# Block inverse of the delta rule: 32x32 block turns on VectorE in place of the products of the turned inverse, and a last level of 32x32 corners

**Trace summary.** The page is one execution under the profiler, slowest core; times in us unless marked ns, Lnnn a source line. Parts: engine busy times, 40 slices in busy tenths (PEclk is TensorE's granted clock), DMA queues, the critical chain, the costliest instruction groups (busy, mean ns, idle before and its releaser), DMA issues.

```text
span 2440.9 us, 40493 instructions
## 1 busy us (share of the span) xinstructions
PE 2411.3 (99%) x18716; PEld 2210.0 (91%) x18716; DVE 1359.4 (56%) x1130; ACT 989.9 (41%) x936; POOL 192.0 (8%) x139
## 2 busy tenths in 40 slices
PE   8999999999999999999999999999999999999999
PEld 7999988998998998988789999877998999999897
DVE  5597666545444445455558567585554554555553
ACT  4643145443333333344453364265433333333332
POOL 0004120020120110120000002000000000000000
PEclk9999999999999999999999999999999999999999
DMA  7553046655656555665556644244554754755654
GB/s 222 169 156 88 21 156 226 194 185 205 186 194 199 183 206 187 193 226 188 180 153 193 191 139 141 76 155 144 179 190 156 241 185 163 231 182 178 215 160 138
DMA packets 334534, 425.44 MB, mean 174 GB/s; under 512 B 4186, under 2 KB 249358, under 8 KB 333982
## 3 DMA queue, kind: packets, MB, share of 16 engines
q1 hardware_dynamic: 333053, 418.55, 52.2%
q0 software_dynamic: 1136, 4.17, 0.5%
q10 hardware_dynamic: 176, 0.14, 0.0%
HBM read 420.75 MB, written 2.10 MB: 173 GB/s over the span
## 4 chain that ended last, share of the span: by engine, by line
PE 91%; DVE 5%; issue 2%; ACT 2%; DMA 0%; POOLq 0%; POOL 0%; DVEq 0%; ACTq 0%
PE PS L621 81%; PE PS L820 2%; PE PS L711 1%; DVE ring_r L1925 1%; PE PS L657 1%; PE PS L994 1%; PE PS L1274 0%; DVE ring_r L2195 0%; PE PS L1178 0%; ACT arena_r L1348 0%; PE PS L878 0%; PE PS L933 0%; PE PS L1102 0%; PE PS L925 0%; DMA arena<-in_attn_norm 0%
## 5 line engine op out<-in xcount | busy, mean ns | idle before, releaser
L621 PE MATMUL PS<-arena_r,arena_r 128*128 128x256 f32 (+1 forms) x6944 | 1544.1, 300 | 3.7 <-DVE ring_r L2195 1.4
L621 PEld LDWEIGHTS PS<-arena_r,arena_r 128*128 128x128 f32 x6944 | 1123.4, 188 | 60.3 <-issue 4.3
L1883 DVE TENSOR_TENSOR ring_r<-ring,arena_r 128x2048 fp32r<-128x2048 f32 x316 | 730.5, 2316 | 658.8 <-ACT arena_r L1348 658.8
L1348 ACT ACTIVATE arena_r<-ring 128x2048 fp32r<-128x2048 f32 (+1 forms) x394 | 691.6, 1761 | 976.2 <-PE PS L621 971.4
L621 PE MATMUL PS<-arena_r,ring_r 128*128 128x256 f32 x3072 | 852.2, 277 | 0.0
L621 PEld LDWEIGHTS PS<-arena_r,ring_r 128*128 128x128 f32 x3072 | 578.7, 188 | 0.0
L621 PE MATMUL PS<-ring_r,arena_r 128*128 128x512 f32 (+1 forms) x1504 | 539.0, 372 | 0.0
L621 PE MATMUL PS<-arena_r,actT_r 128*128 128x512 f32 (+1 forms) x1184 | 454.3, 384 | 0.0
L621 PEld LDWEIGHTS PS<-ring_r,arena_r 128*128 128x128 f32 x1504 | 275.9, 188 | 49.7 <-issue 1.4
L621 PEld LDWEIGHTS PS<-arena_r,actT_r 128*128 128x128 f32 x1184 | 222.3, 188 | 44.6
L621 PE MATMUL PS<-actT_r,arena_r 128*128 128x256 f32 (+1 forms) x656 | 184.5, 281 | 0.0
(11 more groups left out here) (336 smaller groups left out, 1443.5 us busy)
## 6 DMA issues: line engine op xcount, KB each, us to landing
ring<-in_w_ffn_up SPq DMA_DIRECT2D x32, 2048.0 KB, 9.3
ring<-in_w_ffn_down SPq DMA_DIRECT2D x32, 2048.0 KB, 8.0
ring<-in_w_in SPq DMA_DIRECT2D x22, 2048.0 KB, 8.0
ring<-in_w_gate SPq DMA_DIRECT2D x22, 2048.0 KB, 8.1
ring<-in_w_up SPq DMA_DIRECT2D x22, 2048.0 KB, 8.1
ring<-in_w_in SPq DMA_DIRECT2D x32, 1024.0 KB, 5.3
ring<-in_w_out SPq DMA_DIRECT2D x16, 2048.0 KB, 8.2
ring<-in_w_down SPq DMA_DIRECT2D x12, 2048.0 KB, 8.0
```

What stands on the lines that cost most here:

```text
L621: mm = pe.matmul(dst, r32(w, early), r32(x, early), start=first and q == 0, stop=last and q == 2)
L1348: return act.activation(dst, src, ACT.Copy, scale=scale)
L1883: v.tensor_tensor(r32(u), u, high_of(high_home(n, i, j)), ALU.subtract).then_inc(S["w_low"], counts(units, j))
```

**Old kernel.**

| what | us |
|---|---|
| time, median of 3 runs | 2443.51 (2441.5 to 2444.57) |
| span of the profiled execution | 2440.9 |
| TensorE (PE) busy | 2411.3, 99% of the span |
| VectorE (DVE) busy | 1359.4, 56% |
| ScalarE (ACT) busy | 989.9, 41% |
| share of PE in the chain that ended last | 91% |
| share of the line of the inverse's products (L820) in that chain | 2% |
| mean granted TensorE clock | 0.996 of full speed |

**Computes.**

```python
def wkv7_scan(r, decay, k, v, a_vec, b_vec):
...
    def step(S, inp):
        r_t, w_t, k_t, v_t, a_t, b_t = inp
        sa = jnp.einsum('bhij,bhj->bhi', S, a_t)
        S = S * w_t[:, :, None, :] + sa[..., None] * b_t[:, :, None, :] + v_t[..., None] * k_t[:, :, None, :]
        y = jnp.einsum('bhij,bhj->bhi', S, r_t)
        return S, y

    S0 = jnp.zeros((B, H, N, N), jnp.float32)
    _, y = lax.scan(step, S0, xs)
    return jnp.swapaxes(y, 0, 1)
```

**Patch.**

- The first plain inverse Di is no longer made by TensorE (DTi times the identity) and copied by ScalarE. VectorE turns DTi into it, block by block of 32x32 (block_turn), at a time when nothing lies outside the diagonal 32x32 blocks.
- In the four levels up to blocks of 32, TensorE makes F and the product that is added to Di, but no longer the one that is added to DTi. VectorE turns the new Di into DTi (block_turn_back).
- In the last level only the one 32x32 corner of each matrix that is not zero is made: F with 32 rows and 32 columns, and from it the corner of DTi. VectorE copies both out of PSUM and neither masks nor adds.
- The first pool half now stands ahead of the first level's F, and the others between F and the second product of a level. The last low part that VectorE makes between levels comes one level earlier.

```diff
--- before.py
+++ after.py
@@ -103,8 +103,8 @@
 SIGNALS = """
     w_used const_loaded zeroed rows_loaded norm_turned waup_loaded gup_loaded y_ready x_loaded sum_step
     out_stored w_low x_low rms_placed side_turned z_copied x1_low in_low head_sums wa_ready kk_squared head_acts
-    rkr_ready bk_ready bk_copied bk_turned ar_ready score_masked score_ready dt_ready d_turned d_ready d_added
-    dt_added f_ready f_masked df_ready dft_ready shifted v_turned v_placed at_placed s_placed0 s_placed1
+    rkr_ready bk_ready bk_copied bk_turned ar_ready score_masked score_ready dt_ready d_ready d_added
+    dt_turned f_ready f_masked df_ready corner_ready corner_placed shifted v_turned v_placed at_placed s_placed0 s_placed1
     zc_ready zc_copied u_ready u_placed0 u_placed1 s_ready pool_ready y_copied gate_copied yn_ready yn_turned
     ffn1_relu ffn1_low ptok_loaded side_copied pproj_loaded proj_ready groups_read half_used sw_loaded low_rank
     gw2_loaded silu_qk lb_in level_ready gsc_masked gsc_ready gv_turned gkv_copied gsc_summed gs_step o_copied
@@ -228,6 +228,10 @@
 
     LO, HI = slice(0, C), slice(C, P)
     HALF = [LO, HI]
+
+    B32 = C // 2
+    EARLIER = [slice(C * e, C * e + B32) for e in range(2)]
+    LATE = [slice(C * e + B32, C * e + C) for e in range(2)]
 
 
     ss, ms, sq, rs = (small[:, 2 * i:2 * i + 2] for i in range(4))
@@ -820,10 +824,6 @@
                         mm = pe.matmul(PS[h, bank, at:at + C], lhs(h, m, c, e), rhs(h, m, c, e), start=True, stop=True)
             return mm
 
-        for g in range(4):
-            pe.wait_ge(S["dt_ready"], g + 1)
-            pe.wait_ge(S["score_masked"], 2 * HM - 3 + g)
-            inverse_group(g, INV[g], lambda h, m, c, e: DTi[h, m, c, :], lambda h, m, c, e: eye64[h]).then_inc(S["d_turned"], 1)
         def turn_v(c):
 
             for m in range(HM):
@@ -832,33 +832,51 @@
                                    eye64[HALF[e]], start=True, stop=True)
             mm.then_inc(S["v_turned"], 1)
 
-        for lv in range(len(LEVELS)):
-            last = lv == len(LEVELS) - 1
-            pool_half(lv)
+        def corner_group(g, bank, rows, lhs, rhs):
+
+
+            for m in range(4 * g, 4 * g + 4):
+                for c in range(NCH):
+                    for e in range(2):
+                        at = (m % 4 * NCH + c) * B32
+                        mm = pe.matmul(PS[rows[e], bank, at:at + B32], lhs(m, c, e), rhs(m, c, e), start=True, stop=True)
+            return mm
+
+        pool_half(0)
+        for lv in range(len(LEVELS) - 1):
             for g in range(4):
                 if lv == 0:
+                    pe.wait_ge(S["score_masked"], 2 * HM - 3 + g)
                     pe.wait_ge(S["d_ready"], g + 1)
                 else:
                     pe.wait_ge(S["d_added"], 4 * (lv - 1) + g + 1)
-                    pe.wait_ge(S["dt_added"], 4 * (lv - 1) + g + 1)
                 inverse_group(g, INV[g], lambda h, m, c, e: G[h, m, e, c, 0:C], lambda h, m, c, e: Di[h, m, c, :])\
                     .then_inc(S["f_ready"], 1)
-            if last:
-                pe.wait_ge(S["shifted"], 3)
-                for c in range(2):
-                    turn_v(c)
+            pool_half(1 + lv)
             for g in range(4):
                 pe.wait_ge(S["f_masked"], 4 * lv + g + 1)
-                if not last:
-                    if g >= 2:
-                        pe.wait_ge(S["d_added"], 4 * lv + g - 1)
-                    inverse_group(g, 4 + g % 2, lambda h, m, c, e: DTi[h, m, c, :], lambda h, m, c, e: Fi[h, m, c, :])\
-                        .then_inc(S["df_ready"], 1)
-                inverse_group(g, INV[g], lambda h, m, c, e: Fi[h, m, c, :], lambda h, m, c, e: DTi[h, m, c, :])\
-                    .then_inc(S["dft_ready"], 1)
+                if lv:
+                    pe.wait_ge(S["dt_turned"], 4 * (lv - 1) + g + 1)
+                if g >= 2:
+                    pe.wait_ge(S["d_added"], 4 * lv + g - 1)
+                inverse_group(g, 4 + g % 2, lambda h, m, c, e: DTi[h, m, c, :], lambda h, m, c, e: Fi[h, m, c, :])\
+                    .then_inc(S["df_ready"], 1)
+
+        for g in range(2):
+            pe.wait_ge(S["d_added"], 4 * (len(LEVELS) - 2) + 2 * g + 2)
+            corner_group(g, INV[g], LATE, lambda m, c, e: G[EARLIER[e], m, e, c, B32:C],
+                         lambda m, c, e: Di[EARLIER[e], m, c, 0:B32]).then_inc(S["f_ready"], 1)
+        pe.wait_ge(S["shifted"], 3)
+        for c in range(2):
+            turn_v(c)
+        for g in range(2):
+            pe.wait_ge(S["dt_turned"], 4 * (len(LEVELS) - 2) + 2 * g + 2)
+            pe.wait_ge(S["f_masked"], 4 * (len(LEVELS) - 1) + 2 * g + 2)
+            corner_group(g, INV[2 + g], EARLIER, lambda m, c, e: Fi[LATE[e], m, c, 0:B32],
+                         lambda m, c, e: DTi[LATE[e], m, c, B32:C]).then_inc(S["corner_ready"], 1)
         pool_half(len(LEVELS))
 
-        pe.wait_ge(S["dt_added"], 4 * len(LEVELS))
+        pe.wait_ge(S["corner_placed"], 4)
         pe.wait_ge(S["v_placed"], 2)
         pe.wait_ge(S["at_placed"], 2)
 
@@ -1492,9 +1510,6 @@
         pool_in(0)
         high1(7, 2)
         pool_in(1)
-        for g in range(4):
-            act.wait_ge(S["d_turned"], g + 1)
-            copy(Di[:, 2 * g:2 * g + 2].rearrange("p m c j -> p (m c j)"), PS[:, INV[g], :]).then_inc(S["d_ready"], 1)
         def place_v(c):
             act.wait_ge(S["v_turned"], c + 1)
             for e in range(2):
@@ -1506,9 +1521,10 @@
         for q in range(2, 4):
             pool_in(q)
             high1(8, q - 2)
-        act.wait_ge(S["f_ready"], 4 * len(LEVELS))
+        act.wait_ge(S["f_ready"], 4 * (len(LEVELS) - 1) + 2)
         for e in range(2):
             copy(G[HALF[e], :, e, :, 0:C], AR[HALF[e], :, :, 0:C]).then_inc(S["at_placed"], 1)
+        act.wait_ge(S["dt_turned"], 4 * (len(LEVELS) - 1))
         place_v(0)
         place_v(1)
         pool_in(4)
@@ -2017,6 +2033,16 @@
         v.wait_ge(S["z_copied"], 7)
         shift(2, tmp1, 0, 4).then_inc(S["shifted"], 1)
         low1(7, 0)
+        def block_turn(g):
+
+            return v.transpose(Di[:, 2 * g:2 * g + 2].rearrange("p m c j -> p (m c j)"),
+                               DTi[:, 2 * g:2 * g + 2].rearrange("p m c j -> p (m c j)"))
+
+        def block_turn_back(g):
+
+            return v.transpose(DTi[:, 2 * g:2 * g + 2].rearrange("p m c j -> p (m c j)"),
+                               Di[:, 2 * g:2 * g + 2].rearrange("p m c j -> p (m c j)"))
+
         for g in range(2 * HM):
             m, e = g // 2, g % 2
             if g in (0, 2):
@@ -2024,6 +2050,9 @@
             v.wait_ge(S["score_ready"], g + 1)
             scores = PS[:, (g + 2) % 4, :].rearrange("p (c j) -> p c j", c=NCH)
             v.tensor_tensor(G[:, m, e], scores, over(tri, NCH), ALU.mult)
+            if g >= 10 and g % 2 == 0:
+                v.wait_ge(S["dt_ready"], g // 2 - 4)
+                block_turn(g // 2 - 5).then_inc(S["d_ready"], 1)
             v.tensor_tensor(DTi[HALF[e], m], scores[HALF[e], :, 0:C], over(con("level1")[HALF[e]], NCH), ALU.mult)\
                 .then_inc(S["score_masked"], 1)
             if e:
@@ -2035,9 +2064,9 @@
                 v.wait_ge(S["z_copied"], 8)
                 shift(2, tmp1, 4, 4).then_inc(S["shifted"], 1)
                 low1(7, 1)
+        v.wait_ge(S["dt_ready"], 4)
+        block_turn(3).then_inc(S["d_ready"], 1)
         low1(7, 2)
-
-        v.wait_ge(S["dt_ready"], 4)
 
         def eight(a, g):
             return a[:, 2 * g:2 * g + 2].rearrange("p m c j -> p (m c) j")
@@ -2045,22 +2074,47 @@
         def bank8(b):
             return PS[:, b, :].rearrange("p (q j) -> p q j", q=8)
 
+        def block_added(lv, g):
+            v.wait_ge(S["df_ready"], 4 * lv + g + 1)
+            v.tensor_tensor(eight(Di, g), bank8(4 + g % 2), eight(Di, g), ALU.add).then_inc(S["d_added"], 1)
+
+        def block_turned(lv, g):
+            v.wait_ge(S["d_added"], 4 * lv + g + 1)
+            block_turn_back(g).then_inc(S["dt_turned"], 1)
+
+        def corners(a, g, rows, columns):
+            return a[rows, 4 * g:4 * g + 4, :, columns].rearrange("p m c j -> p (m c) j")
+
+        def bank16(b, rows):
+            return PS[rows, b, :].rearrange("p (q j) -> p q j", q=16)
+
         v.wait_ge(S["bonus_done"], 1)
-        for lv in range(len(LEVELS)):
+        for lv in range(len(LEVELS) - 1):
             mask = con("levels")[:, lv * C:(lv + 1) * C]
             for g in range(4):
                 v.wait_ge(S["f_ready"], 4 * lv + g + 1)
                 v.tensor_tensor(eight(Fi, g), bank8(INV[g]), over(mask, 8), ALU.mult).then_inc(S["f_masked"], 1)
-            for g in range(4):
-                if lv < len(LEVELS) - 1:
-                    v.wait_ge(S["df_ready"], 4 * lv + g + 1)
-                    v.tensor_tensor(eight(Di, g), bank8(4 + g % 2), eight(Di, g), ALU.add).then_inc(S["d_added"], 1)
-                v.wait_ge(S["dft_ready"], 4 * lv + g + 1)
```

(22 more changed lines are left out.)

**Effect.** The kernel needs nearly the same time, 0.25% less.

| | before | after |
|---|---|---|
| time, median of 6 runs, us | 2444.64 (2441.5 to 2445.86) | 2437.9 (2432.83 to 2442.97) |
| span of the profiled execution, us | 2440.9 | 2435.6 |
| mean granted TensorE clock | 0.996 | 0.993 |

The ratio is 0.9975 (95% interval 0.9964 to 0.9987): faster, by about 6 us. The forecast was 2429 us, a gain of 14.3 us, and less than half of that came. The new kernel's times also spread over 10 us where the old one's six spread over 4; nine later ones of the old kernel, taken beside the experiments, spread over 6.

A forecast was written before the change was run, and what follows sets the result against it. The prediction took TensorE to bound the kernel: 22.8 us of products removed, less 6.5 us idle before the first pool half and 2 us of small waits, gave 14.3 us net, so 2429 us, range 2422 to 2438.

The forecast's parts named there:

- small waits: In the levels on TensorE and VectorE, with more around the corners: waits put at 2 us, given back from the gain.
- TensorE's full clock: Everything behind the change is TensorE's work at its full granted clock and should move earlier whole; no loss was priced.
- TensorE bounds the stretch, and its removed products come off the chain: From 217.94 us: the first turn's 3.88 us and one product in each of four levels, 15.1 us, leave the chain.
- The last level in 32x32 corners at half the price: Last level: if passes over 32 columns take half the time, 3.8 us of its 7.6 us go.
- A block turn costs as much as an ordinary VectorE operation: VectorE's block turns: no row prices one; estimated at the 0.69 us of a 128x512 operation.
- The slow turn that was feared: 32-bit block turns on VectorE: at 2.5 us each about 2460 us, at 1.3 us 2438 us; slower overall given 0.03.
- The first pool half starts late because of the low part behind the block turns: Before the first level: four block turns delay the low part to near 224.4 us, leaving TensorE 6.5 us idle.
- VectorE and TensorE are level, so waits appear in the levels: In the levels: both engines need 10.6 us a level, so small waits appear, 2 us with those around the corners.

**Why the prediction missed.**

**The main cause.** The change made the kernel only 6 us faster, where 14 us were forecast, above all because it also moved VectorE's low part of one weight tile from behind the fourth level's adds to a place ahead of the third level's. There its operand isn't ready: ScalarE's high part waits for a pool tile that TensorE finishes in that same level. VectorE stood for 4.4 us with ready adds behind it, TensorE idled 3.4 us, and then ran at half clock, so that 192 passes took 8.36 us instead of 5.82 us. That is 5.9 us in one level. With this one low part put back into the fourth level, the third took 11.4 us instead of 16.8 us.

**The step that failed** is the term for TensorE's waits in the levels, "small waits", 2 us. It came from comparing busy times, 10.6 us a level on TensorE and on VectorE, with one low part counted in each of three levels; it didn't follow a low part back to who makes its operand and when. In its place the runs showed 5.9 us for that one low part and 1.2 us of small waits. A second step failed with it: the forecast took TensorE's full clock for granted, and the pool half behind the first wait lost 1.95 us to half clock. In the profiles, 5.5 us of the 14.3 us came. Of the 8.8 us missing, 5.1 us are these waits (7.1 us less the 2 us allowed), 1.95 us the clock behind the first wait, and 1.7 us products that saved less than forecast.

**TensorE bounds the stretch, and its removed products come off the chain: right.** The first turn's 3.88 us are gone, and a level's products take 7.78 us instead of 11.35 us. That makes 3.88 + 4 x 3.57 = 18.2 us, where 19.0 us were forecast.

**The last level in 32x32 corners at half the price: nearly right.** Its 256 passes took 1.13 + 1.20 + 1.45 + 0.90 = 4.7 us, about 18 ns a pass beside 30 ns for 64x64, and before they took 7.6 us. The gain is 2.9 us and not 3.8 us.

**A block turn costs as much as an ordinary VectorE operation: right.** A turn of 128x512 32-bit elements took 691 ns, a mask of the same size 680 ns. The slow turn that was feared, 1.3 or 2.5 us each, was not seen. The Trainium skill, VectorE: DVE Perf Modes, section on the three transpose paths, says that this operation turns 32x32 blocks each for itself. The kernel fits that: it turns only while nothing lies outside the diagonal blocks, and makes the last level's corner by products.

**The first pool half starts late because of the low part behind the block turns: right in its place, short in its price.** It was expected at 224.4 us and began at 224.53 us. But TensorE had been idle for 5.4 us by then (6.5 us were forecast; the rest went to scores that came later), its granted clock stood at 0.50, and the pool half took 5.02 us instead of 3.07 us. The forecast had taken the full clock for granted. With the old first turn's products left in as filler the idle time was 1.5 us, the clock stayed at 1.00 and the pool half took 3.13 us.

**VectorE and TensorE are level, so waits appear in the levels: not seen where the operands were ready.** One run put the low part of the third level back into the fourth and made the one that the first pool half needs earlier, ahead of the last four score groups. In its levels TensorE waited 0.45 and 0.31 us, neither put down to VectorE, and the kernel took 2424.43 us beside 2443.73 us before (ratio 0.9921, 0.9906 to 0.9935). So with two places in VectorE's order mended the change is worth 19 us, and these two places kept two thirds of it back. With only the earlier one moved, ahead of the scores, it took 2428.3 us; with only the other put back, 2434.36 us.

**The sum from the profiles.** Taken off by fewer and smaller products: 18.2 + 2.9 = 21.1 us. Given back: 5.4 us idle and 1.95 us of clock at the first pool half, 3.4 us idle and 2.5 us of clock in the third level, and 1.16 us because the last scores came later (their products began at 214.88 us, before at 213.72 us; one block turn, 0.62 us, is ahead of them). That leaves 6.7 us. The scan's first product began at 290.71 us instead of 296.20 us, 5.5 us earlier, and the span fell by 5.3 us. The 1.2 us between are mostly small waits around the 32x32 products, 0.29, 0.43 and 0.35 us.

**What stays open** is what lets TensorE's clock fall, and so what a wait costs. A wait of 3.4 us in the third level was followed by half clock in the profile of the new kernel and of the one with filler, and by full clock in the profile of the one whose first low part alone had been moved ahead of the scores. With only the third level's low part put back, the clock fell behind waits of 0.29 and 0.96 us around 32x32 products; with both moved, waits of 0.56 and 0.96 us in the same place were followed by full clock. The clock's share is therefore not a fixed price. It is a likely reason for the spread of the new kernel's times: its fastest execution, 2432.83 us, had a mean granted clock of 0.995, its slowest, 2442.97 us, 0.992, and the other four, within 1.3 us of each other, 0.993. In which stretch these executions lost their clock is not on record.

**What to carry to other kernels.**

When an operation is moved earlier in an in-order engine's program, follow its operand to its producer: busy time that fits into the engine's load still blocks everything behind it if the operand comes late, and the products that seem to be freed were perhaps what covered another wait. Work taken from a TensorE that never rested can leave it idle, and then the idle time is paid once as such and often again at half clock, here in four of five profiled waits of 3.4 us and more. Before a product is replaced, find out what else was done while it ran, here a low part of 2.3 us.

**What the runs showed of the hardware.**

- The granted clock fell from 1.00 to 0.50 in waits of TensorE of 5.4 us (two executions) and in or 0.3 us behind waits of 3.4 us (two of three executions that had this wait). The Trainium skill, TensorE: Matmul & The Clock Gate, section on the HAM clock gate, states that the clock has only these two levels, 2.4 and 1.2 GHz. The traces agree: the stretches on both sides of a change show plain 1.00 and plain 0.50. The same section states that the number of slow products at a kernel's start varies from run to run. What is seen here behind a wait fits that: after the same 3.4 us wait 192 passes took 8.36, 7.36 and 5.82 us in three kernels.
- A 32-bit product of 32x32 by 32x32 costs about 18 ns a pass and one of 64x64 by 64x64 about 30 ns, when products alternate between two heads on different partitions. A quarter of the stationary values and half of the moving columns save 40%, not half.
- VectorE's block turn of 32-bit data from SBUF to SBUF takes as long as its mask of that size: 691 ns beside 680 ns for 128x512.
